# Six more matrix units on split weights, with their low halves made by GpSimd

**Trace summary.** The page is one execution under the profiler, slowest core; times in us unless marked ns, Lnnn a source line. Parts: engine busy times, 40 slices in busy tenths (PEclk is TensorE's granted clock), DMA queues, the critical chain, the costliest instruction groups (busy, mean ns, idle before and its releaser), DMA issues.

```text
span 300.8 us, 6563 instructions; the slowest of 8 cores (297.9 to 300.8 us)
## 1 busy us (share of the span) xinstructions
PE 280.5 (93%) x2418; PEld 262.0 (87%) x2418; DVE 227.3 (76%) x534; ACT 187.6 (62%) x386; POOL 44.6 (15%) x77
## 2 busy tenths in 40 slices
PE   0799999999999999999999999999999999999960
PEld 0599888999988888888999999999999999899950
DVE  1686488879787786856788837888999979999920
ACT  3677064567357688666948106988888877787300
POOL 0000251013085140001200000100000001031320
PEclk9999999999999999999999999999999999999995
DMA  7999999999988777789679989999999999996006
GB/s 169 318 335 295 259 351 326 298 314 328 336 275 232 211 192 205 208 212 257 195 248 300 310 249 271 273 295 306 305 290 332 315 276 297 294 308 214 2 0 76
DMA packets 23631, 77.29 MB, mean 257 GB/s; under 512 B 3568, under 2 KB 5008, under 8 KB 23472
## 3 DMA queue, kind: packets, MB, share of 16 engines
q1 hardware_dynamic: 22768, 75.89, 83.9%
q10 hardware_dynamic: 544, 0.29, 0.9%
q0 software_dynamic: 288, 0.70, 0.6%
HBM read 75.59 MB, written 1.27 MB: 256 GB/s over the span
## 4 chain that ended last, share of the span: by engine, by line
PE 88%; DVE 4%; DMA 2%; ACT 1%; issue 1%; POOL 0%; SPq 0%; DVEq 0%; ACTq 0%; POOLq 0%
PE ps L1152 23%; PE ps L1132 21%; PE ps L1116 10%; PE ps L1137 10%; PE ps L1181 7%; PE ps L1097 4%; PE ps L1184 3%; DMA x<-xt 2%; PE ps L1280 2%; PE ps L1239 2%; DVE w_lo L763 1%; PE ps L1262 1%; PE ps L1165 1%; PE ps L1222 1%; PE ps L1199 1%
## 5 line engine op out<-in xcount | busy, mean ns | idle before, releaser
L551 ACT ACTIVATE w_hi<-w 128x1024 fp32r<-128x1024 f32 (+1 forms) x96 | 98.3, 1032 | 22.4 <-DMA w<-wall 17.1
L763 DVE TENSOR_TENSOR w_lo<-w,w_hi 128x1024 bf16<-128x1024 f32 (+1 forms) x84 | 101.5, 1223 | 1.0 <-ACT w_hi L551 0.3
L1132 PE MATMUL ps<-hl,w_hi 128*128 128x284 f32 x480 | 77.9, 304 | 0.0
L1132 PEld LDWEIGHTS ps<-hl,w_hi 128*128 128x128 f32 x480 | 65.3, 189 | 2.8 <-issue 2.7
L1137 PE MATMUL ps<-b,w_lo 128*128 128x142 bf16 x480 | 40.9, 226 | 0.0
L1152 PE MATMUL ps<-a_op,w 128*128 128x142 f32 x256 | 33.5, 286 | 0.1
L1137 PEld LDWEIGHTS ps<-b,w_lo 128*128 128x128 bf16 x480 | 29.7, 98 | 4.0
L560 ACT ACTIVATE tmp<-ps 128x142 f32<-128x142 f32 x56 | 15.9, 285 | 26.5 <-PE ps L1137 26.4
L1152 PEld LDWEIGHTS ps<-a_op,w 128*128 128x128 f32 x256 | 31.7, 190 | 0.4 <-issue 0.4
L1152 PE MATMUL ps<-xn,w 128*128 128x142 f32 x224 | 29.2, 286 | 0.0
L1181 PE MATMUL ps<-ghl,w_hi 128*128 128x280 f32 x176 | 28.5, 303 | 0.6 <-DVE w_lo L763 0.6
(11 more groups left out here) (150 smaller groups left out, 403.0 us busy)
## 6 DMA issues: line engine op xcount, KB each, us to landing
w<-wall SPq DMA_DIRECT2D x128, 512.0 KB, 8.3
w<-wall SPq DMA_DIRECT2D x8, 384.0 KB, 8.7
row<-rows SPq DMA_DIRECT2D x1, 1600.0 KB, 24.1
x<-xt SPq DMA_DIRECT2D x4, 384.0 KB, 8.8
xa<-xa SPq DMA_DIRECT2D x1, 568.0 KB, 13.7
w<-ws SPq DMA_DIRECT2D x1, 512.0 KB, 23.8
tab<-tabs SPq DMA_DIRECT2D x1, 384.0 KB, 11.0
y<-u_merged_x SPq DMA_DIRECT2D x2, 140.0 KB, 5.1
```

What stands on the lines that cost most here:

```text
L551: act.activation(high_part(n), raw(n), ACT.Copy).then_inc(w_hi_done, 1)
L763: dve.tensor_tensor(low_part(n), raw(n), high_part(n).bitcast(F32), ALU.subtract).then_inc(w_lo_done, 1)
L1132: pe.matmul(bank(n)[:, 0:2 * NA], high_part(slot)[:, P * k:P * k + P], hl[:, k].rearrange("p h t -> p (h t)"), start=k == 0, stop=k == KT ...
```

**Old kernel.**

- time, median of 3 runs: 301.32 us (301.13 to 301.7)
- profiled execution, time: 302.61 us
- profiled execution, span of the slowest core: 300.8 us
- TensorE busy: 280.5 us, 93%
- VectorE busy: 227.3 us, 76%
- ScalarE busy: 187.6 us, 62%
- GpSimd busy: 44.6 us, 15%
- share of TensorE in the chain that ended last: 88%
- L763, low half of a slot on VectorE, x84: mean 1223 ns
- L551, high half of a slot on ScalarE, x96: mean 1032 ns
- L945, VectorE operation on two inputs of 140 columns: mean 355 ns
- from 100 to 170 us: TensorE busy: 10.00 us of every 10
- from 140 to 150 us: ScalarE busy: 9.95 us of 10
- from 160 to 170 us: share of the DMA engines, rate: 1.00, 296 GB/s

**Task.**

```python
h = rms_norm(x, ln_mix_g[l])
proj = h @ w_in[l]
u, vg, q, k, v, gates = jnp.split(proj, SPLITS, axis=-1)
vn = layer_norm(jax.nn.gelu(vg), ln_v_g[l], ln_v_b[l])
a_out = gmlp_spatial(jax.nn.gelu(u), vn, w_s[l], b_s[l])
...
b_out = swa_prompt(q, k, v, attn_sinks[l])
...
gate_a, gate_b = jnp.split(jax.nn.sigmoid(gates), 2, axis=-1)
merged = gate_a * (a_out @ w_pa[l]) + gate_b * (b_out @ w_pb[l])
x = x + merged @ w_o[l]
f, conv_new = conv_ffn(rms_norm(x, ln_ffn_g[l]), w_up[l], w_conv[l], b_conv[l], w_down[l], conv_state)
x = x + f
y = rms_norm(x, ln_final_g)
```

**Modification.** Six units lose their place among the whole ones and are split: ga 1, 4 and 7, pb 4 and 7, and o 5. Their low halves are not made by VectorE but by GpSimd, four slots ahead, and are counted by a semaphore of their own, which both TensorE and the reload of the raw slot wait for. The other split units keep VectorE. The two regions of ga and pb results go the way of other split units of their kind: ScalarE copies one region to `tmp`, VectorE adds the other (and for pb then multiplies by the gate in a further operation); o 5 takes two VectorE operations where it took one.

```diff
-    return {"u": m < 6, "gb": m % 3 == 0, "ga": m % 3 == 1, "pa": m == 0, "pb": m in (0, 1, 4, 7), "o": m < 3 or m == 5,
+    return {"u": m < 6, "gb": m % 3 == 0, "pa": m == 0, "pb": m < 2, "o": m < 3,
             "a": m < 4 or m > 20, "val": m % 2 == 0 or m < 4 or m > 20}.get(kind, False)
...
+LOW_BY_POOL = [("ga", 1), ("ga", 4), ("ga", 7), ("pb", 4), ("pb", 7), ("o", 5)]
+BY_POOL = [n for n in SPLIT if n in [SLOTS_OF[UNIT[u]][0] for u in LOW_BY_POOL]]
+BY_DVE = [n for n in SPLIT if n not in BY_POOL]
+AHEAD_POOL = 4
...
         def low_done(n):
 
-            return w_lo_done, PLACE[n] + 1
+            return (w_lo_by_pool, BY_POOL.index(n) + 1) if n in BY_POOL else (w_lo_done, BY_DVE.index(n) + 1)
...
+            def weight_low(n):
+
+                pool.wait_ge(w_hi_done, PLACE[n] + 1)
+                pool.tensor_tensor(low_part(n), raw(n), high_part(n).bitcast(F32), ALU.subtract).then_inc(w_lo_by_pool, 1)
+
...
             for n in range(EARLY, len(UNITS)):
                 kind, m = UNITS[n]
+                for c in slots_ahead(n, AHEAD_POOL):
+                    if c in BY_POOL:
+                        weight_low(c)
...
                 for c in slots_ahead(n, AHEAD_LO):
-                    if c != BEFORE_GATES:
+                    if c != BEFORE_GATES and c not in BY_POOL:
                         weight_low(c)
```

More of the change, by code:

```diff
@@ L324, in program @@
         col_in, row_in, tab_in, ws_in, cache_in, xa_in = (sem(n) for n in ("col_in", "row_in", "tab_in", "ws_in", "cache_in", "xa_in"))
-        w_hi_done, w_lo_done = sem("w_hi_done"), sem("w_lo_done")
+        w_hi_done, w_lo_done, w_lo_by_pool = sem("w_hi_done"), sem("w_lo_done"), sem("w_lo_by_pool")
         unit_done, part_done = sem("unit_done"), sem("part_done")
```

**Predicted.** It took TensorE's pace per unit, gapless from 100 to 176 us, plus any new wait, as the bound: 1.7 us won less 0.7 us of stall, 1.0 us gained, so 300.3 us, range 299.2 to 301.6 us.

**Effect.** Slower: a run takes 1.8% more time than it did.

The change made the kernel slower: 307.4 us in the middle of three runs (306.59 to 308.07), against 301.51 us for the kernel before on the same chip. The ratio is 1.0183, with a 95% interval of 1.0161 to 1.0205, so by the ratio about 5.5 us more (the two medians lie 5.9 us apart). In a fourth run the clock of one die was low for much of the time; that run is left out, and so are such runs, and such cores of a profile, in all that follows.

A forecast was written before the change was run, and what follows sets the result against it.

The forecast's parts named there:

- The pace of TensorE: From 100 to 176 us: a whole unit takes 1.91 us, a split one 1.63, so six units take 1.7 us off the path.
- GpSimd comes in time and is nearly idle, so its work costs nothing: GpSimd's subtractions, 2.8 to 3.4 us each, asked for 6.5 to 8 us ahead, come in time and lie beside the path.
- the last sentence on the slower side: GpSimd's long operations slow VectorE while late weights eat the gain: 1.5 us of stalls beyond it, 302.4 us; slower, chance 0.15.
- ScalarE takes its added cut, and the halves of the attention output reach pb 2 just in time: ScalarE's one full stretch, 140 to 150 us, takes one 1.04 us cut more; the halves still reach pb 2 in time.
- The wait behind pb 7: Output projection's first unit: last merged tiles come some 0.6 us later, up to 1.6, counted as 0.7 us of stall.
- Later stages keep what is won or lost, unless weights come late: Down-stream stages, with TensorE gapless, keep the 1.0 us gain unless their weights arrive too late.
- the fear that busy DMA engines would eat a gain: DMA engines, at full share from 160 us on, already set when later weights arrive, so the gain is waited away.

**Why the prediction was wrong.**

The prediction expected a gain of 1.0 us; the kernel lost about 5.5. The main cause is a lock-out between GpSimd and VectorE. The change gave GpSimd six subtractions of 128 x 1024, 2.7 us each, whose two inputs lie in SBUF. While one of them runs, a VectorE operation whose inputs both lie in SBUF does not advance: a low half of 1.22 us took 3.41, a subtraction of 0.31 us took 2.04. TensorE, gapless before in the stretch from the first value product to the feed-forward, then stopped in four places to wait for VectorE. With the six units still split but their low halves made by VectorE, this stretch took 79.2 us instead of 82.7, so the lock-out accounts for 3.6 of the 5.5 us, net of what the low halves cost VectorE. Six such subtractions on constants, added to the kernel before with nothing else changed, lengthened it by the same 3.6 us, and by 5.3 us on those cores where TensorE's granted clock also fell to 0.50 behind its stops; the kernel was slower by a factor of 1.0146 (1.0107 to 1.0184), this fall of the clock included, which the changed kernel does not have. GpSimd fills at the same places, which read nothing and kept it busy for 4.0 us each, cost 1.0017 (0.9996 to 1.0038). Cut into eight pieces each, the subtractions of the changed kernel cost 1.0073 instead of 1.0183.

The Trainium skill, page "SBUF — State Buffer", section "Who interferes with whom", says that VectorE's second pair of SBUF ports is GpSimd's only pair, that it is an exclusive lock for a whole instruction, and that a VectorE instruction with two SBUF inputs contends with a GpSimd one that reads SBUF, not with one that only writes. The traces agree on who waits for whom: 2.04 us against a GpSimd subtraction, 1.22 us unchanged beside a fill, 0.74 us unchanged for two operations with an input in PSUM. The section adds that copies, casts and products with a scalar can enter modes that use both ports and then contend with GpSimd too; a product by a column that took 1.09 us instead of 0.29 beside a fill, and two that took 2.33 us instead of 0.62 beside a subtraction, fit that.

Point by point:

- **The pace of TensorE** (1.91 us for a whole unit, 1.63 for a split one, 1.7 us won by six). Right for the three units of the gates: with the low halves on VectorE the gates took 47.42 us instead of 48.55, 0.38 us for each of three units, a little more than the 0.28 that was counted. Behind them the gain did not show, since TensorE waited there for VectorE's low halves and merged tiles.
- **GpSimd comes in time and is nearly idle, so its work costs nothing.** This is the step that failed: the cost was put at nothing, and it was 3.6 us. GpSimd did come in time: its subtraction took 2.4 us undisturbed and up to 3.3 us, where 2.8 to 3.4 was forecast, and TensorE never waited for a low half of GpSimd's in the changed kernel. But "in time" and "idle" were asked of GpSimd alone. What its operations do to the engine beside it was left to the last sentence on the slower side, as 302.4 us and a chance of 15%. Yet it made up most of the outcome, with no late weights beside it: with GpSimd's part given to VectorE the same six splits cost 1.0087, with it 1.0183.
- **ScalarE takes its added cut, and the halves of the attention output reach pb 2 just in time.** Almost: TensorE stopped there for 0.3 us, since VectorE's step on the halves, 0.75 us before, took 1.91 behind a GpSimd subtraction. ScalarE was not the cause.
- **The wait behind pb 7.** Named rightly, sized at 0.7 us, measured at 1.6: with no low halves on GpSimd, the three units behind pb 7 took 7.68 us when it was split and 6.09 when it was whole. In the changed kernel the copy out of PSUM came 1.6 us behind pb 7 and not at once, since ScalarE had the copy of pb 6, two short conversions and a cut of 1.05 us to do first: the end of the given range instead of its middle. With this term alone put right, the prediction's own sum would have come out at no change: 1.7 us won, 1.6 us lost.
- **What was not seen at all.** Also without GpSimd the split kept costs of its own. The output projection's first split unit waited 0.91 us for the last half of the merged tiles, since VectorE had the low half of o 5 to make first. In sum the six splits with their low halves on VectorE lengthened the stretch by 2.0 us net; with pb 7 left whole, the other five still lengthened it by 0.2 us, where 1.4 us was to be won.
- **Later stages keep what is won or lost, unless weights come late.** They kept the loss: from the first unit of the feed-forward to the last factors it took 117.3 us before and after on core 4. No stop of TensorE there was for a weight that came late; the longest before the last unit, 0.6 us for a low half, is in both kernels. So the fear that busy DMA engines would eat a gain was not put to the test, as there was no gain.

The sign could have been had from the trace of the kernel before. GpSimd had one product there at a busy place, and VectorE's timeline beside it shows the lock-out. GpSimd, core 6 of the kernel before:

```profile
148.01 1.74 POOL L492 TENSOR_TENSOR s_pa<-s_pa,gate_a 128x568 f32<-128x568 f32 x1 [4.95 <-DVE s_pa L777]
```

VectorE, same core:

```profile
146.41 1.22 DVE L763 TENSOR_TENSOR w_lo<-w,w_hi 128x1024 bf16<-128x1024 f32 x1
...
148.42 2.42 DVE L763 TENSOR_TENSOR w_lo<-w,w_hi 128x1024 bf16<-128x1024 f32 x1
...
151.95 1.22 DVE L763 TENSOR_TENSOR w_lo<-w,w_hi 128x1024 bf16<-128x1024 f32 x1
```

The same operation takes 1.22, 2.42 and 1.22 us, and the long one starts 0.41 us behind GpSimd's product; a mean of 1223 ns over 84 of them hides it. An estimate from these rows: a low half that starts within a GpSimd subtraction of some 2.4 us loses up to 2.2 us. Six of them, in a stretch where VectorE was 78% busy (from 60 to 170 us), could well put more waits in front of TensorE than the 1.7 us that there were to win.

What stays open: how much of the 5.5 us each single subtraction costs. The six splits cost 2.0 us of the stretch alone, the six subtractions 3.6 us alone at full clock, and both together 5.5 us, so the sums agree. But the losses do not lie in the same places: added to the kernel before, the subtractions cost nothing in the gates, while in the changed kernel they cost 2.1 us there.

**What to carry to other kernels.**

Before work is moved from VectorE to an idle GpSimd, look in VectorE's timeline, not at its means, for operations that lengthen while GpSimd runs; count each GpSimd operation that reads SBUF as time in which VectorE's operations on two SBUF inputs stand still, and keep it out of stretches where such an operation is awaited. Products with a column are to be looked at too, since two kinds of them were held up here, one even by a fill. Where it has to be there, cut it: eight pieces won back 3.3 us here, at twice GpSimd's own time. And a unit whose result is waited for at once should keep the shortest way out of PSUM, even if its matrix work is a little slower. Where TensorE stops, look at its granted clock behind the stop as well: in one kernel here the fall cost some cores 1.6 us beyond the stops themselves.

**What the runs showed of the hardware that was not expected.**

- GpSimd and VectorE hold each other off by the instruction, in both directions: VectorE's 0.31 us became 2.35 us behind a GpSimd subtraction of constants; GpSimd's 2.38 us became 3.32 us behind a VectorE low half of 1.22 us that began 0.12 us earlier.
- Against GpSimd fills of 1 us each, VectorE's operations on two SBUF inputs kept their 1.22 us and 0.3 us; a product with a column went from 0.29 to 1.09 us. Beside a GpSimd subtraction two products of the scores with a column took 2.33 us instead of 0.62.
- Cutting GpSimd's 1024 columns into eight pieces raised its time for a slot from 2.4 us to 4.5 us where little disturbed it, 0.56 us for a piece of 128 columns. The Trainium skill, page "GPSIMD Engine Reference", section "When to use GPSIMD", puts its two-input work at about twice VectorE's time; uncut, 2.38 against 1.22 us here, the trace agrees.
- TensorE's granted clock can fall behind a short stop, on some cores and not on others. With six GpSimd subtractions added to the kernel before, every core stopped for 1.71 and 0.45 us within the output projection; on five of eight the clock then was 0.50 (the 1.2 GHz level) and 36 matmul records took 6.30 us, on three it stayed at 1.00 and they took 4.63 us.
